# Retrieval scores held on chip for two tiles, attention scores computed with their sign turned, and gather rings of 8 and 8 rows

## The chip, the cores and the metric

The kernel runs on one core of a Trainium2 chip, in float32 throughout. The metric is the device time of one execution in microseconds (us); lower is better. The program is one launch, with five instruction streams written out by hand (SyncE, GpSimd, ScalarE, VectorE, TensorE: SP, POOL, ACT, DVE, PE below) that meet through semaphores.

## The reference

One layer (DEPTH is 1) over 1,024 tokens of width 1,024:

```
u = rmsnorm(h);  proj = u @ w_in
  A: 8 query heads on 2 key heads, window of 2 chunks, sinks, ALiBi
     e = exp(scores - m), m = max(max(scores), sink); probs = e / (sum(e) + exp(sink - m))
  B: causal conv, Mamba-2 chunked scan over 16 heads, gated norm
  C: 8 heads, own chunk and 8 previous ones, bias by relative distance, softmax
h += concat(norm(A), norm(B), norm(C)) @ w_out
h += peer(rmsnorm(h))
h += sigmoid(rmsnorm(h) @ w_gate) * (p @ w_proj)

peer(u):                                    # 8 retrieval heads
  q = u @ w_query;  sc = q . sub_keys       # (token, head, 2, 128)
  top 16 of each side; 16 x 16 sums; best 16 of these -> 16 expert numbers
  gates = softmax(best scores)
  out = sum_e gelu(u . expert_u[e]) * gate_e * expert_v[e]
```

Each token so picks 128 experts, and for each one row of `peer_u` and one of `peer_v` (4 KB each) must be read: 1,024 x 128 x 2 rows of 4 KB, 1.07 GB.

## The kernel before, in words

Tokens stand on the 128 partitions, so there are 8 tiles of 128 tokens, and the dense work goes in 4 groups of 2 tiles. The whole order is one list of steps (`whole_program`), which every engine walks, doing its own part of each step:

- `before_slots` (line 288): the dense front of group 0 (projections, attention A and C, scan B, output projection), the queries of units 0 and 1, and the retrieval of heads 0 and 1.
- 1,068 **slots** (`slot_steps`, line 234). Slot n gathers one row of `peer_u` per token (`gather_u`, line 925: one indirect DMA of 128 rows, 512 KB), takes its product with the normalised tile (`dot`, line 1703; the multiply-reduce is line 1709), and gathers the value row of slot n - 44 (`gather_v`, line 939). PE adds value rows into PSUM four at a time (`values`, line 2147; the matmuls are line 2165, 16 of them for four rows), in slots 47, 51, 55 and so on. Within every 16 slots six `top` steps on DVE find the experts of the head two ahead, and `s_in` on SP fetches that head's scores.
- Beside the slots (`beside_slots`, line 296) lie the dense fronts and queries of groups 1, 2 and 3 (slots 11 to 222, 222 to 474, 474 to 726), spread by a table of costs, and after slot 740 the output gates of each tile.

**The rings.** Rows of `peer_u` land in a ring of RU = 7 rows of SBUF, rows of `peer_v` in a ring of RV = 12. POOL issues all gathers in the order of the slots: in each slot one of u, then one of v. `gather_u(n)` waits until the product of slot n - 7 is taken; `gather_v(n)` until the four rows that hold the place of row n are summed (`v_free` counts fours). When the dense work is done the space of the weights is free, and from u row 735 and v row 696 (`GROW_U`, `GROW_V`; both near slot 735 to 740) the rings are larger by MORE_U = 6 and MORE_V = 4 rows. `front_gone` (line 917) makes POOL wait there for the last query scores to be copied and their DMA to have landed.

**The scores.** `q_s` is one unit (two heads) of a tile's query products: PE multiplies them into one PSUM bank, ACT copies the bank to `k.sc` (line 1219), SP writes it to DRAM (`keep_scores`, line 792), and later reads one head at a time back into one of two buffers of `s_in` (`scores_in`, line 798), after waiting until the head two before is done with. DVE's `top` steps 0 and 1 work on `s_in` (lines 1644 to 1648, then line 1657 and on).

**The start.** In `before_slots` DVE first waits for the tile read back from DRAM and forms the normalised tile in PSUM (`keep_un`, line 1701), then does `top` for heads 0 and 1, each followed by the exponential of the gates on ACT (`g_exp`, line 1225) and their division (`g_norm`); only then come the dots of slot 0. On ACT the copies of query unit 1 (lines 1033, 1212, 1219) come before `g_exp(0)`. POOL's first gather waits for the expert numbers of head 0.

**Attention.** For both A and C, DVE adds the bias to the scores and takes the row's maximum in one instruction (lines 1471 and 1505), waits for itself, turns the sign of the maximum with a small instruction (lines 1476 and 1509), and ACT takes exp(score + negated maximum) (lines 1071 and 1087); PE then transposes the result (lines 1947 and 1991). In group 0 no gather runs yet; in groups 1 to 3 this lies beside the slots.

Of the kernel before, what the change touches and what calls it, by code (L numbers as in the profile page):

```python
# [8 lines left out]
ALU = mybir.AluOpType  # L9
# [28 lines left out]
GT = 2  # L38
# [3 lines left out]
RU, RV, Q = 7, 12, 4  # L42
# [3 lines left out]
GROW_U, GROW_V = 735, 696  # L46
# [187 lines left out]
def slot_steps(n):  # L234
# [10 lines left out]
    if k + 1 < TILES * PH and s == 8:  # L245
        out.append(("s_in", k + 1))
# [199 lines left out]
class Trunk:  # L446


    def __init__(self, nc, ctx, io):
# [48 lines left out]
        self.a_max = sb("a_max", [P, GT, A_HEADS])  # L498
# [3 lines left out]
        self.c_max = sb("c_max", [P, GT, C_HEADS])  # L502
# [22 lines left out]
        self.sc = in_yT(1024, 1024).rearrange("p (b n) -> p b n", n=UNIT)  # L525
# [51 lines left out]
        self.s_in = sb("s_in", [P, 2, 2 * PK])  # L577
# [3 lines left out]
        self.cand = sb("cand", [P, TOPK, TOPK])  # L581
# [4 lines left out]
        self.hot = sb("hot", [P, 2 * TOPK, TOPK])  # L586
        self.halves = sb("halves", [P, 2, TOPK])
# [15 lines left out]
        self.scores = dram("scores", (TILES * PH, P, 2 * PK))  # L603
# [9 lines left out]
        for g in range(GROUPS):  # L613
# [17 lines left out]
        self.sc_here = [sem(f"scores{b}_in") for b in range(2)]  # L631
# [4 lines left out]
        self.sc_out = [sem(f"scores{b}_out") for b in range(2)]  # L636
        (self.consts_in, self.row_in, self.consts_made, self.a_dist, self.ext_made,
         self.ext_out, self.skew_out, self.skew_cut, self.far_made, self.a_bias_full, self.sub_here, self.rows_ready,
         self.qk_ready, self.zeroed, self.steps_made, self.row_gain_in, self.act_link, self.dve_link, self.w_free, self.n1_root,
         self.n1_rs, self.xn_full, self.sq_sum, self.rooted, self.hn_full, self.a_neg_full, self.a_p_full, self.se_full, self.se_exp,  # L640
         self.pv_done, self.c_neg_full, self.c_p_full, self.yn_root, self.yn_rs, self.yn_full, self.bn_root, self.bn_rs, self.bn_full,
# [6 lines left out]
            "consts_in row_in consts_made a_dist ext_made "  # L648
            "ext_out skew_out skew_cut far_made a_bias_full sub_here rows_ready "
            "qk_ready zeroed steps_made row_gain_in act_link dve_link w_free n1_root "  # L650
            "n1_rs xn_full sq_sum rooted hn_full a_neg_full a_p_full se_full se_exp "
            "pv_done c_neg_full c_p_full yn_root yn_rs yn_full bn_root bn_rs bn_full "
# [58 lines left out]
def sync_program(nc, sp, k, io):  # L711
# [77 lines left out]
    def score_no(t, u):  # L789
        return t // GT * GT * QUERY_UNITS + u * GT + t % GT  # L790

    def keep_scores(t, u):
        copied(("q_s", t, u))
        n = score_no(t, u)
        sp.dma_start(k.scores[t * PH + 2 * u:t * PH + 2 * u + 2].rearrange("h p n -> p h n"),
                     k.sc[:, n % 2, :].rearrange("p (h n) -> p h n", h=2)).then_inc(k.sc_out[n % 2], 16)

    def scores_in(kk):
        n = score_no(kk // PH, kk % PH // 2)
        sp.wait_ge(k.sc_out[n % 2], (n // 2 + 1) * 16)  # L800
        if kk >= 2:
            sp.wait_ge(k.idx_full, kk - 1)
        sp.dma_start(k.s_in[:, kk % 2, :], k.scores[kk]).then_inc(k.sc_here[kk % 2], 16)

# [12 lines left out]
    def gate_weights():  # L817
        for lt in range(GT):
            filled(("q_s", LAST - GT + 1 + lt, QUERY_UNITS - 1))
            sp.wait_ge(k.sc_out[lt], 16 * GROUPS * QUERY_UNITS)  # L820
# [24 lines left out]
    for step in whole_program(LATER["SP"]):  # L845
# [26 lines left out]
        elif kind == "n2" and (at[0] + at[1]) % GT == 0:  # L872
            keep_tiles(at[0] // GT)
        elif kind == "q_s":
            keep_scores(*at)
        elif kind == "s_in":
            scores_in(*at)
        elif kind == "un_in":
            stream_in(*at)
# [1481 lines left out]
```

## Time and profile before

| | |
|---|---|
| median of 3 runs | 3,662.83 us (3,650.51 to 3,663.44) |
| the profiled execution's own time | 3,658.07 us |
| its span, first to last instruction | 3,656.3 us |
| busy share of the span: PE, DVE, ACT, POOL | 70%, 60%, 22%, 54% |
| moved by DMA | 1,291.23 MB, mean 353 GB/s |
| first gather issued | 321 us from the start |

The durations below are from the profiled execution, whose own time is 1.8 us over its span and 4.8 us under the median of the runs. "Busy" on POOL is the time in which it issues a gather; the transfer goes on after it. A wait "remote" is one whose releaser the trace doesn't tell. The DMA share of a stretch is the mean time of packets over 16 DMA engines; packets overlap a little, so it can be somewhat over 1.

### The profile page before, as it was taken

The page shows a single profiled execution, that of the slowest core. Times are in us where ns is not written, and L with a number is a line of the kernel's source. Part 1 is how long each engine was busy: PE and PEld are TensorE (multiplying, and loading weights), DVE is VectorE, ACT ScalarE, POOL GpSimd, SP SyncE. Part 2 cuts the span into 40 slices and gives each one's busy share as a digit, 9 for nine tenths or more (in the row PEclk, how much of TensorE's full clock was granted, in tenths as well). Part 3 has the DMA queues.
Part 4 walks back from the last instruction along what each step waited for, and adds up shares of the span by engine and source line. Part 5 has one row for each costly group of instructions (what it writes and reads, how often), then busy time and mean ns, then how long its engine had stood idle before and what let it go on. Part 6 is the DMA issues. An engine that isn't in the chain of part 4 may idle for free.

```text
span 3656.3 us, 34248 instructions
## 1 busy us (share of the span) xinstructions
PE 2543.5 (70%) x11010; PEld 1225.9 (34%) x11010; DVE 2196.3 (60%) x5390; ACT 821.2 (22%) x2006; POOL 1966.4 (54%) x2064
## 2 busy tenths in 40 slices
PE   8998776866878667767768757666773546555556
PEld 5754344532333445232333434332230111111111
DVE  1336866666565766586556666576665666665740
ACT  3432233222122222221122222231121111111110
POOL 0002544555555555556565555566556766666764
PEclk9999887778989877868889876777896767767777
DMA  4437998899999998989999998999999999999996
GB/s 176 149 125 290 379 344 323 293 373 362 420 419 420 353 353 320 354 319 396 420 418 420 356 359 314 346 362 381 412 400 418 419 378 392 389 380 384 389 363 259
DMA packets 352232, 1291.23 MB, mean 353 GB/s; under 512 B 39048, under 2 KB 61744, under 8 KB 333368
## 3 DMA queue, kind: packets, MB, share of 16 engines
q0 software_dynamic: 294912, 1073.87, 75.5%
q1 hardware_dynamic: 57144, 215.17, 15.2%
q8 instruction: 91, 1.49, 0.2%
q14 instruction: 85, 0.70, 0.1%
HBM read 1268.28 MB, written 24.15 MB: 353 GB/s over the span
## 4 chain that ended last, share of the span: by engine, by line
PE 29%; DVE 16%; issue 16%; DMA 13%; another core or an unknown queue 12%; POOL 11%; ACT 4%; POOLq 0%; DVEq 0%; SPq 0%; ACTq 0%
DVE u_ring L1709 7%; DMA u_ring<-peer_u,idx_u 6%; PE ps L2165 6%; DMA v_ring<-peer_v,idx_v 5%; POOL v_ring L950 5%; PE ps L1894 5%; PE ps L2098 4%; POOL u_ring L936 4%; PE ps L2013 3%; PE ps L2087 2%; POOL front L936 1%; PE ps L1981 1%; PE ps L2196 1%; PE ps L2005 1%
## 5 line engine op out<-in xcount | busy, mean ns | idle before, releaser
L936 POOL DMA_INDIRECT u_ring<-peer_u,idx_u x889 | 850.1, 956 | 1104.4 <-DVE dots L1709 541.8
L1709 DVE CUSTOM_DVE_ANT_0 u_ring<-u_ring,ps 128x1024 f32<-128x1024 f32 x889 | 1062.4, 1217 | 303.0 <-DMA u_ring<-peer_u,idx_u 200.1
L950 POOL DMA_INDIRECT v_ring<-peer_v,idx_v x940 | 903.0, 961 | 444.8 <-issue 266.9
L2165 PE MATMUL ps<-v_ring,spread 128*32 128x512 f32 x3760 | 694.8, 784 | 420.0 <-DMA v_ring<-peer_v,idx_v 235.4
L1894 PE MATMUL ps<-front 128*128 128x512 f32 x1024 | 463.4, 605 | 29.2 <-issue 27.6
L2165 PEld LDWEIGHTS ps<-v_ring,spread 128*32 128x32 f32 x3760 | 137.9, 131 | 805.2 <-issue 801.7
L1894 PEld LDWEIGHTS ps<-front 128*128 128x128 f32 x1024 | 193.9, 193 | 289.9 <-issue 289.6
L2098 PE MATMUL ps<-front 128*128 128x512 f32 x512 | 236.6, 613 | 25.3 <-issue 24.7
L2013 PE MATMUL ps<-front 128*128 128x256 f32 x768 | 192.0, 404 | 6.4 <-issue 4.0
L1709 DVE CUSTOM_DVE_ANT_0 front<-front,ps 128x1024 f32<-128x1024 f32 x135 | 161.0, 1217 | 54.6 <-DMA front<-peer_u,idx_u 45.4
L2013 PEld LDWEIGHTS ps<-front 128*128 128x128 f32 x768 | 151.2, 203 | 50.2 <-issue 29.4
L2196 PE MATMUL ps<-front 128*128 128x512 f32 x256 | 127.5, 649 | 44.1 <-issue 40.1
L936 POOL DMA_INDIRECT front<-peer_u,idx_u x135 | 129.9, 963 | 49.4 <-issue 38.1
L2098 PEld LDWEIGHTS ps<-front 128*128 128x128 f32 x512 | 97.6, 195 | 161.4 <-issue 160.2
L2087 PE MATMUL ps<-front 128*128 128x512 f32 x256 | 123.3, 639 | 34.9 <-issue 34.9
L2165 PE MATMUL ps<-front,spread 128*32 128x512 f32 x336 | 83.3, 870 | 81.8 <-issue 46.0
L1505 DVE CUSTOM_DVE_ANT_0 front<-ps,front 128x640 f32<-128x640 f32 (+2 forms) x64 | 42.1, 657 | 138.0 <-PE ps L1981 75.6
L950 POOL DMA_INDIRECT front<-peer_v,idx_v x84 | 79.2, 942 | 57.0 <-remote 33.9
L1991 PE MATMUL ps<-ident,front 128*128 128x128 f32 x240 | 53.9, 363 | 74.1 <-ACT front L1087 69.2
L1981 PE MATMUL ps<-front 64*128 64x128 f32 x480 | 87.5, 338 | 14.7 <-issue 7.3
L2196 PEld LDWEIGHTS ps<-front 128*128 128x128 f32 x256 | 51.5, 208 | 123.9 <-issue 123.2
L1075 ACT ACTIVATE front<-ps 128x512 f32<-128x512 f32 (+2 forms) x94 | 54.3, 577 | 168.8 <-remote 113.4
(259 smaller groups left out, 3118.3 us busy)
## 6 DMA issues: line engine op xcount, KB each, us to landing
front<-weight_blocks SPq DMA_DIRECT2D x140, 1024.0 KB
v_ring<-peer_v,idx_v POOLq DMA_INDIRECT x940
u_ring<-peer_u,idx_u POOLq DMA_INDIRECT x889
front<-x SPq DMA_DIRECT2D x16, 512.0 KB
scores<-front SPq DMA_DIRECT2D x32, 256.0 KB
s_in<-scores SPq DMA_DIRECT2D x64, 128.0 KB
front<-c_bias_all SPq DMA_DIRECT2D x32, 192.0 KB
front<-keys_turned SPq DMA_DIRECT2D x4, 1024.0 KB
```

The source lines that it names most:

```text
L936: nc.gpsimd.indirect_dma_start(row, None, io["peer_u"][0], bass.IndirectOffsetOnAxis(ap=k.idx_u[:, t % 2, j:j + 1], axis=0)).then_inc(here ...
L950: nc.gpsimd.indirect_dma_start(row, None, io["peer_v"][0], bass.IndirectOffsetOnAxis(ap=k.idx_v[:, m % 2, column:column + 1], axis=0)).the ...
L1075: act_fn((k.pT_a if key[0] == "a_t" else k.pT_c)[:, no % 2, 0:n, :], ps[:, 0:n * P].rearrange("p (k n) -> p k n", n=P), ACT.Copy).then_inc ...
L1709: nc.vector.tensor_tensor_reduce(out=row, in0=row, in1=k.un_ps, scale=1.0, scalar=0.0, op0=ALU.mult, op1=ALU.add, accum_out=k.dots[:, t % ...
L1894: last = mm(ps, k.uT[:, half * WCH + c, cols(t)], w[:, c, :], start=(half == 0 and c == 0), stop=(half == 1 and c == WCH - 1))
L1981: last = mm(ps[:, n * P:(n + 1) * P], k.qT_c[side, i // 2, cols(t)], k.kT_c[side, i // 2, kt % 6, :], start=True, stop=True)
L1991: last = turn(ps[:, j * P:(j + 1) * P], k.c_logits[:, (first + n) % 2, at:at + P], ident)
L2013: last = mm(ps[:, 0:NG], w[:, j, c % 2 * P:(c % 2 + 1) * P], k.uT[:, j, :], start=(j == 0), stop=(j == DCH - 1))
L2087: last = mm(ps, k.uT[:, c, cols(t)], w[c // WCH][:, c % WCH, :], start=(c == 0), stop=(c == DCH - 1))
L2098: last = mm(ps, k.yT[:, k.o_chunks[part] + j, cols(t)], w[:, j, :], start=(part == 0 and j == 0), stop=(part == 3 and j == WCH - 1))
L2165: last = mm(k.acc_ps[32 * j:32 * j + 32, half * 512:(half + 1) * 512], centres[:, at:at + 32], row[:, half * 512:(half + 1) * 512], start= ...
L2196: last = mm(ps[:, half * 512:(half + 1) * 512], k.fT[:, c, :], k.wg[:, c, half * 512:(half + 1) * 512], start=(c == 0), stop=(c == DCH - 1))
```

## The change

1. Scores: `k.sc`, `s_in`, the DRAM tensor `scores`, `keep_scores`, `scores_in`, the `s_in` steps and the semaphores around them go. ACT copies each unit into `k.scores`, a buffer of SBUF for two whole tiles (2 x 8 heads x 256 values, 16 KB of each partition), and `top` works on it in place. ACT's copy for tile t waits until DVE has taken the same heads of tile t - 2. `cand` now shares the memory of `hot`.
2. Rings: 8 rows for u, 8 for v, u grows at row 736. v grows at row 696 as before.
3. Attention: the query gains, the ALiBi bias, the relative bias and the sinks are turned in sign, so the scores come negated, DVE takes the minimum, which is what ACT adds; ACT scales by -1. The small sign instructions go.
4. Start: `top` and `g_exp` of head 0 come right after query unit 0, ahead of `keep_un` and of unit 1's copies on ACT; then `top` and `g_exp` of head 1, then both `g_norm`.

```diff
-RU, RV, Q = 7, 12, 4
+RU, RV, Q = 8, 8, 4
-GROW_U, GROW_V = 735, 696
+GROW_U, GROW_V = 736, 696
@@ slot_steps
-    if k + 1 < TILES * PH and s == 8:
-        out.append(("s_in", k + 1))
@@ before_slots
-    out = front_steps(0) + query_steps(0, [0]) + [("un_in", 0), ("s_in", 0), ("s_in", 1), ("un", 0)] + query_steps(0, [1])
-    for k in range(2):
-        out += [("top", k, i) for i in range(6)] + [("g_exp", k), ("g_norm", k)]
-    return out + [("s_in", 2)]
+    tops = [[("top", k, i) for i in range(6)] + [("g_exp", k)] for k in range(2)]
+    return (front_steps(0) + query_steps(0, [0]) + [("un_in", 0)] + tops[0] + query_steps(0, [1])
+            + [("un", 0)] + tops[1] + [("g_norm", 0), ("g_norm", 1)])
@@ Trunk
-        self.s_in = sb("s_in", [P, 2, 2 * PK])
+        self.scores = sb("scores", [P, 2, PH, 2 * PK])
-        self.cand = sb("cand", [P, TOPK, TOPK])
+        self.cand = self.hot[:, 0:TOPK, :]
-        self.scores = dram("scores", (TILES * PH, P, 2 * PK))
@@ sync_program: the steps q_s and s_in do nothing there any more
-    def keep_scores(t, u):
...
-    def scores_in(kk):
...
@@ gpsimd_program, front_gone
-            pool.wait_ge(k.sc_out[lt], 16 * GROUPS * QUERY_UNITS)
@@ scalar_program
-            act_fn(k.a_bias[:, i, :], k.dist[:], ACT.Copy, scale=-slope).then_inc(k.a_bias_full, 1)
+            act_fn(k.a_bias[:, i, :], k.dist[:], ACT.Copy, scale=slope).then_inc(k.a_bias_full, 1)
@@ scalar_program, c_s (a_s and a_o alike)
-        act.wait_ge(k.c_neg_full, o + 1)
+        copied(("c_s", g, half, n))
-        act_fn(part, part, ACT.Exp, bias=k.c_neg[:, lt, i:i + 1], accum_out=...)
+        act_fn(part, part, ACT.Exp, bias=k.c_neg[:, lt, i:i + 1], scale=-1.0, accum_out=...)
@@ scalar_program, q_s
-        if o:
-            act.wait_ge(k.sc_out[t % GT], o * 16)
-        act_fn(k.sc[:, t % GT, :], ps, ACT.Copy).then_inc(copied_, 1)
+        if t >= 2:
+            act.wait_ge(k.scores_taken, (t - 2) * PH + 2 * u + 2)
+        act_fn(k.scores[:, t % 2, 2 * u:2 * u + 2, :], ps.rearrange(...), ACT.Copy).then_inc(copied_, 1)
@@ vector_program, scale_gains: the sinks too
+        ts(k.sink, k.sink, -1.0, None, ALU.mult).then_inc(k.sink_turned, 1)
@@ vector_program, c_s (a_s alike)
-            out=k.c_logits..., scalar=NEG, op0=ALU.add, op1=ALU.max, accum_out=k.c_max[:, lt, i:i + 1]).then_inc(copied_, 1)
-        dve.wait_ge(copied_, b.done)
-        ts(k.c_neg[:, lt, i:i + 1], k.c_max[:, lt, i:i + 1], -1.0, None, ALU.mult).then_inc(k.c_neg_full, 1)
+            out=k.c_logits..., scalar=-NEG, op0=ALU.add, op1=ALU.min, accum_out=k.c_neg[:, lt, i:i + 1]).then_inc(copied_, 1)
@@ vector_program, top
             if step == 0:
-                dve.wait_ge(k.sc_here[kk % 2], (kk // 2 + 1) * 16)
-            part = k.s_in[:, kk % 2, step * PK:(step + 1) * PK]
+                copied(("q_s", t, head // 2))
+            part = k.scores[:, t % 2, head, step * PK:(step + 1) * PK]
...
+            if step:
+                last.then_inc(k.scores_taken, 1)
```

## Rows read from the trace of the kernel before

**Rows 1.** The page: the span, and the two DMA queues that carry data.

```profile
span 3656.3 us, 34248 instructions
...
q0 software_dynamic: 294912, 1073.87, 75.5%
q1 hardware_dynamic: 57144, 215.17, 15.2%
```

**Rows 2.** The page: the chain that ended last, by engine and by line.

```profile
PE 29%; DVE 16%; issue 16%; DMA 13%; another core or an unknown queue 12%; POOL 11%; ACT 4%; POOLq 0%; DVEq 0%; SPq 0%; ACTq 0%
DVE u_ring L1709 7%; DMA u_ring<-peer_u,idx_u 6%; PE ps L2165 6%; DMA v_ring<-peer_v,idx_v 5%; POOL v_ring L950 5%; PE ps L1894 5%; PE ps L2098 4%; POOL u_ring L936 4%; PE ps L2013 3%; PE ps L2087 2%; POOL front L936 1%; PE ps L1981 1%; PE ps L2196 1%; PE ps L2005 1%
```

**Rows 3.** Busy time by stretch: start:end, length, PE, PEld, DVE, ACT, POOL busy, PEclk, DMA share, GB/s.

```profile
300.00:900.00 600.00, 445.19 (x1991) 248.43 (x1990) 411.34 (x1054) 171.51 (x427) 314.16 (x326) 0.81 0.90 342
900.00:2100.00 1200.00, 875.23 (x3991) 439.22 (x3989) 754.69 (x1858) 281.23 (x696) 682.40 (x715) 0.84 0.97 383
2100.00:2400.00 300.00, 203.72 (x1074) 120.89 (x1077) 189.52 (x488) 78.02 (x195) 166.32 (x175) 0.75 0.92 344
2400.00:3630.00 1230.00, 722.82 (x2870) 237.49 (x2862) 743.53 (x1739) 176.86 (x413) 799.26 (x834) 0.74 0.99 388
```

**Rows 4.** DMA issues: out<-in, queue, count, KB each.

```profile
scores<-front SPq DMA_DIRECT2D x32, 256.0 KB
s_in<-scores SPq DMA_DIRECT2D x64, 128.0 KB
```

**Rows 5.** The timeline around the first gather, some instructions of it.

```profile
302.64 0.60 ACT L1219 ACTIVATE front<-ps 128x512 f32<-128x512 f32 x1 [0.39 <-PE ps L2124]
...
309.69 1.29 DVE L1701 SCALAR_TENSOR_TENSOR ps<-tile_io,rs,gain_row 128x1024 f32<-128x1024 f32 x1 [27.06 <-DMA tile_io<-stream]
...
310.90 0.29 DVE L1644 MAX8 top<-s_in 128x8 f32<-128x128 f32 x1
...
313.84 0.60 ACT L1033 ACTIVATE front<-ps 128x512 f32<-128x512 f32 x1 [9.70 <-PE ps L1894]
...
321.23 1.09 POOL L936 DMA_INDIRECT u_ring<-peer_u,idx_u  x1 [315.78 <-DVE idx_u L1684]
...
334.11 1.21 DVE L1709 CUSTOM_DVE_ANT_0 u_ring<-u_ring,ps 128x1024 f32<-128x1024 f32 x1
```

**Rows 6.** Groups by line, all engines: busy us, mean ns, idle before.

```profile
L1991 PE MATMUL ps<-ident,front 128*128 128x128 f32 x240 | 53.9, 363 | 74.1 <-ACT front L1087 69.2 <-DVE c_max L1505 3.1 <-issue 1.8
...
L1509 DVE TENSOR_SCALAR c_neg<-c_max 128x1 f32<-128x1 f32 x64 | 9.8, 154 | 2.2
```

**Rows 7.** The timeline where the rings grow.

```profile
2736.16 0.60 ACT L1219 ACTIVATE front<-ps 128x512 f32<-128x512 f32 x1 [1.34 <-PE ps L2124]
...
2740.49 0.94 POOL L936 DMA_INDIRECT front<-peer_u,idx_u  x1 [8.56 <-DMA scores<-front]
```

**Rows 8.** Waits: who for whom, us in total, times, longest.

```profile
POOL u_ring L936 <- DVE dots L1709: 541.8, 212, 12.0
...
DVE u_ring L1709 <- DMA u_ring<-peer_u,idx_u: 200.1, 124, 4.5
...
POOL v_ring L950 <- remote: 137.3, 47, 5.4
...
POOL v_ring L950 <- PE ps L2165: 40.0, 15, 11.2
```

**Rows 9.** Line 950 alone, from the start: (x) is the value gathers issued.

```profile
0.00:600.00 600.00, 52.01 (x55) 0.90 0.67 251
...
0.00:2700.00 2700.00, 654.44 (x680) 0.83 0.89 345
```

**Rows 10.** Line 2165 alone, from the start: (x) is its matmuls, 16 for four rows.

```profile
0.00:600.00 600.00, 32.24 (x185) 6.35 (x186) 0.90 0.67 251
...
0.00:2700.00 2700.00, 452.06 (x2672) 90.95 (x2672) 0.83 0.89 345
```

**Rows 11.** The timeline of POOL: one wait for a free value row.

```profile
1544.76 0.94 POOL L950 DMA_INDIRECT v_ring<-peer_v,idx_v  x1 [11.18 <-PE ps L2165]
```

More of the change, by code:

```diff
@@ L1070, in a_s @@
             part = k.a_logits[:, o % 2, side, 0:n]
-            act_fn(part, part, ACT.Exp, bias=k.a_neg[:, lt, i:i + 1], accum_out=k.a_sum[:, lt, i:i + 1]).then_inc(k.a_p_full, 1)
+            act_fn(part, part, ACT.Exp, bias=k.a_neg[:, lt, i:i + 1], scale=-1.0, accum_out=k.a_sum[:, lt, i:i + 1]).then_inc(k.a_p_full, 1)
     def copy_turned(key, no, n):
@@ L1079, in a_o @@
         part = k.a_sink[:, t % GT, :]
-        act_fn(part, part, ACT.Exp).then_inc(k.se_exp, 1)
+        act_fn(part, part, ACT.Exp, scale=-1.0).then_inc(k.se_exp, 1)
     def c_s(g, half, n):
@@ L1084, in c_s @@
         o, lt = (g * 2 + half) * 8 + n, t % GT
-        act.wait_ge(k.c_neg_full, o + 1)
+        copied(("c_s", g, half, n))
         part = k.c_logits[:, o % 2, 0:len(c_keys(t)) * P]
-        act_fn(part, part, ACT.Exp, bias=k.c_neg[:, lt, i:i + 1], accum_out=k.c_sum[:, lt, i:i + 1]).then_inc(k.c_p_full, 1)
+        act_fn(part, part, ACT.Exp, bias=k.c_neg[:, lt, i:i + 1], scale=-1.0, accum_out=k.c_sum[:, lt, i:i + 1]).then_inc(k.c_p_full, 1)
     def x_copy(g, c):
@@ L1215, in q_s @@
         _, ps, copied_ = filled(("q_s", t, u))
-        o = t // GT * QUERY_UNITS + u
-        if o:
-            act.wait_ge(k.sc_out[t % GT], o * 16)
-        act_fn(k.sc[:, t % GT, :], ps, ACT.Copy).then_inc(copied_, 1)
+        if t >= 2:
+            act.wait_ge(k.scores_taken, (t - 2) * PH + 2 * u + 2)
+        act_fn(k.scores[:, t % 2, 2 * u:2 * u + 2, :], ps.rearrange("p (h n) -> p h n", h=2), ACT.Copy).then_inc(copied_, 1)
     def g_exp(kk):
@@ L1465, in a_s @@
             dve.wait_ge(k.ext_out, 32)
+            dve.wait_ge(k.sink_turned, 1)
         if lt == 0 and p == 0:
@@ L1495, in far_bias @@
         chain.link(nc.vector.memset(far, 0.0))
-        nc.vector.memset(far[CHUNK:P, 0:CHUNK], NEG).then_inc(k.far_made, 1)
+        nc.vector.memset(far[CHUNK:P, 0:CHUNK], -NEG).then_inc(k.far_made, 1)
     def c_s(g, half, no):
-        b, ps, copied_ = filled(("c_s", g, half, no))
+        _, ps, copied_ = filled(("c_s", g, half, no))
         if half == 0 and no == 0:
@@ L1505, in c_s @@
         nc.vector.tensor_tensor_reduce(
[L1506 to L1509 removed]
+            out=k.c_logits[:, o % 2, 0:n], in0=ps[:, 0:n], in1=k.c_bias[:, i % 2, C_KEYS - n:], scale=1.0, scalar=-NEG,
+            op0=ALU.add, op1=ALU.min, accum_out=k.c_neg[:, lt, i:i + 1]).then_inc(copied_, 1)
     def c_o(g, half):
@@ L1647, in sixteen_best @@
         chain.link(nc.vector.max(vals[:, 8:16], scratch))
-        chain.link(nc.vector.max_index(idx[:, 8:16], vals[:, 8:16], scratch))
+        return nc.vector.max_index(idx[:, 8:16], vals[:, 8:16], scratch)
     def top(kk, step):
         if step < 2:
+            t, head = divmod(kk, PH)
             if step == 0:
-                dve.wait_ge(k.sc_here[kk % 2], (kk // 2 + 1) * 16)
-            part = k.s_in[:, kk % 2, step * PK:(step + 1) * PK]
-            sixteen_best(k.top[:, step, :], k.top_i[:, step, :], part, part)
+                copied(("q_s", t, head // 2))
+            part = k.scores[:, t % 2, head, step * PK:(step + 1) * PK]
+            last = sixteen_best(k.top[:, step, :], k.top_i[:, step, :], part, part)
+            if step:
+                last.then_inc(k.scores_taken, 1)
+            else:
+                chain.link(last)
         elif step == 2:
+            dve.wait_ge(k.scores_taken, kk + 1)
             chain.link(nc.vector.tensor_copy(k.top_f[:], k.top_i[:]))
-            chain.link(tt(k.cand[:], k.top[:, 0, :].unsqueeze(2).broadcast_to([P, TOPK, TOPK]),
+            chain.link(tt(k.cand, k.top[:, 0, :].unsqueeze(2).broadcast_to([P, TOPK, TOPK]),
                           k.top[:, 1:2, :].broadcast_to([P, TOPK, TOPK]), ALU.add))
@@ L1662, in top @@
                 dve.wait_ge(k.gexp_full, kk)
-            flat = k.cand[:].rearrange("p a b -> p (a b)")
-            sixteen_best(k.best[:], k.best_i[:], flat, flat)
+            flat = k.cand.rearrange("p a b -> p (a b)")
+            chain.link(sixteen_best(k.best[:], k.best_i[:], flat, flat))
         elif step == 4:
```

61 lines of the change are left out of this document (18 added, 43 removed).

## The prediction

> **What bounds the kernel now.** I began with the DMA queues, since the problem reads 1.07 GB of expert rows whatever the kernel does. The gathers' queue is busy for 75.5% of the span and the queue of everything else for 15.2% [rows 1]; together that is 91%, and nearly nothing moves before the first gather at 321 us [rows 5]. So I read the stretches next: in the 3,330 us from 300 on, the DMA share is 0.97 and 0.99 in two stretches that make 2,430 us, and 0.90 and 0.92 in the other 900 us [rows 3]. No engine is near that: PE is busy for 73% of the second stretch, DVE for 63%, POOL for 57%. The chain of waits says the rest: no engine or line holds most of it; PE has 29%, DVE 16%, DMA 13%, POOL 11% [rows 2]. This is a pipeline close to its transfer limit, whose engines wait in turn for each other through the two rings. What the reader should see in the waits is who runs ahead. POOL waits 541.8 us for DVE to free a u row, and 177.3 us, in 62 waits, for a free v row (137.3 + 40.0; I read "remote" as PE too, since `gather_v` waits mainly for `v_free`) [rows 8]. POOL is thus mostly ahead and held by the rings: the rings' depth is what covers the engines' unevenness.
>
> **The start.** The copy of the first scores ends at 302.64 + 0.60 = 303.24 us, and `top` of head 0 starts at 310.90, after the write to DRAM, the read back and `keep_un`, which comes first on DVE [rows 5]. In the new order and without the round trip, `top` waits for that copy alone and starts 7.7 us earlier. From its start to the first gather is 321.23 - 310.90 = 10.3 us, the same instructions as before. The dots, at 334.11, need both `top`s, `keep_un` (1.29) and both norms as before, so they move as far. Price: -7.7 us, between 0 (if something I don't see holds the first dots) and -7.7. What is moved ahead of other work: `g_exp(0)` on ACT now stands before the copies of query unit 1, the first of which ran at 313.84. ACT would wait for `top` 0 until about 313.3 and then load a table and take the exponential, so that copy is late by 1 to 2 us. PE is then still multiplying the unit's second tile, so I take nothing, with 2 us as the bad end. `keep_un` behind `top` 0 costs nothing, as its tile had landed by 309.69 and only the dots want it.
>
> **The scores' transfers.** Gone are 32 writes of 256 KB and 64 reads of 128 KB, 16.8 MB [rows 4]. Their queue spent 15.2% of 3,656 us on 215.17 MB [rows 1], 2.58 us per MB, so they are worth 43.4 us of the 16 engines' time. It is time on the path only where the transfers are the limit. I take the two stretches above 0.95, 2,430 of 3,330 us or 73%: -32 us, between 0 (the room goes into waits) and -43. SP loses its waits for these scores too; the weight loads queued behind them are not seen to be late, so nothing is added.
> The Trainium skill ("DMA: Bandwidth & Descriptors", "Where 436 GB/s comes from") says that between HBM and SBUF a core's share of the memory, about 358 GB/s, binds; by that the 16.8 MB would be 47 us, all on the path. The trace does not agree that this is the ceiling: it holds 388 GB/s for 1,230 us [rows 3].
>
> **New waits.** ACT's copy of tile t's unit waits for DVE to have taken the same heads of tile t - 2. By the order of the steps the closest case is tile 7, unit 3: its copy is in slot 725, the `top` that it waits for in slot 724; for tile 5 it is 473 against 468, for all others more. PE, which fills the bank, is mostly in the same slot as DVE, so I take 0, with one slot (3 us) as the bad end. Behind it on ACT are only the last queries' copies, and POOL, which wants the last for growing the rings. `top` itself runs on the same shapes in place; `cand` in `hot` is reused in DVE's own order: 0.
>
> **Where the rings grow.** POOL waits 8.56 us until 2740.49 for the last scores to land, while their copy ended at 2736.16 + 0.60 [rows 7]. Without that DMA it may go on some 3.4 us sooner: -3.4, between 0 and that.
>
> **Attention.** 64 sign instructions of 154 ns go in C [rows 6], and 32 small ones in A. They are 9.8 us of DVE in C, on an engine that is not the limit, but each also stands between the maximum and the exponential, for which PE waits 69.2 us in all [rows 6]. Where PE is waiting each removed link pays once; I take half of the 9.8, -5 us, between 0 and -12. The other new forms (a minimum for a maximum, a scale of -1) read and write the same, and I cost them at nothing.
>
> **The rings.** u goes from 7 to 8 rows, v from 12 to 8, and at the growth to 14 and 12 where there were 13 and 16. How many v rows are in use before? At the ends of the stretches 0:600, 0:900 and so on to 0:2700, eight samples, I take the gathers issued less a quarter of the matmuls (16 for four rows): 55 - 185/4 = 9 rows in the first and 680 - 2672/4 = 12 in the last [rows 9, 10]; the six between give 9, 4, 5, 8, 6, 8. In 3 of 8 more than 8 rows are held, so POOL would stand there. With 172 fours to issue before the growth that is some 65 stops; priced as today's average v wait, 177.3/62 = 2.9 us, they make 187 us of standing [rows 8]. That is the upper end; the lower is 0, since POOL stands for u rows anyway. A stop is also a stop for the u row behind it in POOL's queue, so two consumers can starve. What it costs is the part that is on the path. The lines of value rows are 10% of the chain (DMA 5%, POOL 5%), all of DMA and POOL 24% [rows 2]: 19 to 45 us. I take the middle, +32. Against it, DVE waits 200.1 us for u rows to land [rows 8]; an eighth row for seven may spare a seventh of that, 28.6 us, of which again a quarter is on the path: -7, between 0 and -29. The rings together: +25.
>
> **Sum.** -7.7 - 32 - 3.4 - 5 + 25 = -23 us. The profiled execution took 3,658.1 us, so 3,635; that execution was 4.8 us under the median of the runs, 3,662.8, against which this is -0.8%. A measurement of this kernel can tell about 0.5% (18 us) from no change.
>
> **Rivals.**
> *The value ring becomes the bound (slower).* PE does its dense work in long blocks: once POOL stood 11.18 us for a v row even with twelve [rows 11]. With eight there are only two fours: one being summed, one on its way; a block of PE then stops all gathers, the u rows too, and the transfers run dry. Half of the 187 us on the path would give 3,658 - 48 + 94 = 3,704. Against it: the 541.8 us that POOL waits for DVE now are cover. It decides from a net cost of the rings of 71 us on (3,681). Chance 0.20.
> *The savings go into waits.* In the stretches at 0.90 the transfers are not the limit; if the others are held by the engines as well, the 32 us shrink to 10, with the start, the attention, the growth and 16 us for the rings: 3,658 - 26 + 16 = 3,648, no difference. For it speaks that no engine or queue has a majority of the chain. Chance 0.23.
> *The transfers bind everywhere and the rings cost nothing.* Fewer rows in the queue land sooner, so eight rows carry what twelve did, and the full 43 us come off: 3,658 - 60 = 3,598. For it: the samples with 4 to 6 rows held lie in stretches as fast as the others. It is also where the skill's 358 GB/s would lead (above). Chance 0.15.
> *The forecast*, 0.42: 3,635, with 3,615 to 3,655 as its own range.
>
> **How the numbers follow.** Faster by over 0.5% means under 3,644.5: the third rival and 0.36 of the forecast, 0.51. Slower, over 3,681: 0.18 of the first rival. Within 0.5%: the second rival and the remains, 0.31. The range for 8 in 10 leaves out the far half of the first rival and the far part of the third: 3,590 to 3,700.
>
> **What the profile after would show.** First gather near 313.6 and first dot near 326.4; if not, the start's step is wrong. The second queue at about 198 MB, and no wait of DVE for scores. POOL's wait of 8.56 at the growth near 5. POOL's waits for v rows well above 177 us, and those for u rows below 542; if the sum of both stays and PE and DVE don't wait longer for landed rows, the rings cost nothing. If DMA's share falls in the stretches that stood at 0.97 and 0.99, the first rival is at work; if it stays and they get shorter, the saving was real. No wait of ACT's line 1219 for DVE over 3 us. The forecast is wrong if the stretch between first gather and growth, 2,419 us now, gets longer.

## The result, and the profile after

The kernel after takes 3,529.5 us (median of 10 runs), the kernel before 3,662.6 beside it on the same chip: ratio 0.9637, 95% interval [0.9614, 0.966], or -133 us. The forecast was 3,635, and its range ended at 3,590. Even the fastest rival, 3,598, stands 68 us above the result.

The page of the kernel after, whose profiled execution took 3,535.4 us, against [rows 1, 2]:

```profile
span 3533.6 us, 33949 instructions
...
q0 software_dynamic: 294912, 1073.87, 77.4%
q1 hardware_dynamic: 39224, 198.38, 14.2%
...
PE 25%; POOL 21%; issue 17%; DMA 13%; DVE 12%; another core or an unknown queue 9%; ACT 3%; SPq 0%; POOLq 0%; DVEq 0%; ACTq 0%
POOL v_ring L919 9%; POOL u_ring L905 8%; DMA v_ring<-peer_v,idx_v 8%; PE ps L2137 6%; PE ps L1866 6%; DVE u_ring L1681 5%; DMA u_ring<-peer_u,idx_u 4%; PE ps L2070 3%; PE ps L1985 2%; POOL front L905 2%; PE ps L2059 2%; POOL front L919 2%; PE ps L1953 1%; PE ps L1963 1%
```

The second queue has lost its 16.8 MB, as worked out. In the chain POOL rose from 11% to 21%, and PE and DVE fell. The busy time by stretch, to be set beside [rows 3] (the last stretch is longer there):

```profile
300.00:900.00 600.00, 459.03 (x2079) 251.37 (x2078) 429.53 (x1078) 168.71 (x423) 330.37 (x341) 0.84 0.92 358
900.00:2100.00 1200.00, 889.85 (x4221) 463.90 (x4221) 797.93 (x1952) 305.79 (x761) 726.69 (x758) 0.84 0.99 394
2100.00:2400.00 300.00, 216.67 (x1093) 115.61 (x1093) 217.04 (x510) 80.45 (x195) 191.09 (x197) 0.75 0.96 365
2400.00:3450.00 1050.00, 578.78 (x2326) 187.26 (x2326) 647.52 (x1512) 146.45 (x334) 685.87 (x720) 0.74 0.99 391
```

In the same 1,200 us from 900 on, POOL issues 758 gathers where it issued 715, PE does 230 more matmuls, and the DMA share rises from 0.97 to 0.99. The rings are smaller and the transfers keep up better. Who waits for whom (in all, times, longest), beside [rows 8]:

```profile
PE ps L2137 <- DMA v_ring<-peer_v,idx_v: 445.0, 95, 17.3
DVE u_ring L1681 <- DMA u_ring<-peer_u,idx_u: 379.7, 218, 7.5
POOL v_ring L919 <- PE ps L2137: 347.3, 91, 14.7
...
POOL v_ring L919 <- remote: 181.4, 77, 5.1
...
POOL u_ring L905 <- DVE dots L1681: 68.9, 94, 6.0
```

The first of these lines in the kernel before:

```profile
PE ps L2165 <- DMA v_ring<-peer_v,idx_v: 235.4, 58, 15.4
```

POOL stands 528.7 us for value rows (177.3 before) and 68.9 us for u rows (541.8 before): the v ring is now what holds it, as forecast, but the two together fell from 719.1 to 597.6 us. PE and DVE wait longer for rows to land, 445.0 and 379.7 us where it was 235.4 and 200.1, and the kernel is faster all the same: something else that held them has gone. The start and the growth, beside [rows 5, 7]:

```profile
296.58 0.29 DVE L1610 MAX8 top<-scores 128x8 f32<-128x128 f32 x1 [20.81 <-ACT scores L1187]
306.93 1.93 POOL L905 DMA_INDIRECT u_ring<-peer_u,idx_u  x1 [301.48 <-DVE idx_u L1656]
319.36 1.22 DVE L1681 CUSTOM_DVE_ANT_0 u_ring<-u_ring,ps 128x1024 f32<-128x1024 f32 x1
...
2611.75 0.94 POOL L905 DMA_INDIRECT front<-peer_u,idx_u  x1 [0.30 <-issue]
```

From the first gather to the growth it is 2611.75 - 306.93 = 2,304.8 us, before 2,419.3: -114.5. Ahead of the first gather it is -14.3, and behind the growth +6.1 (921.9 against 915.8). So nearly all of the gain lies between, where the rings of 8 and 8 are at work, and the parts on scores and attention too; only the experiments can tell them apart.

### The profile page after: what moved, and what is told of

It is laid out like the page before. It is cut to its first block, busy times and chain, and to the rows that moved or that the text cites. A ratio compares the mean times of both kernels' runs of the same rounds, so it can differ in the third digit from the quotient of the medians.

```text
span 3533.6 us, 33949 instructions
## 1 busy us (share of the span) xinstructions
PE 2474.8 (70%) x11010; PEld 1206.1 (34%) x11010; DVE 2188.6 (62%) x5295; ACT 821.3 (23%) x2006; POOL 1969.9 (56%) x2064
## 4 chain that ended last, share of the span: by engine, by line
PE 25%; POOL 21%; issue 17%; DMA 13%; DVE 12%; another core or an unknown queue 9%; ACT 3%; SPq 0%; POOLq 0%; DVEq 0%; ACTq 0%
POOL v_ring L919 9%; POOL u_ring L905 8%; DMA v_ring<-peer_v,idx_v 8%; PE ps L2137 6%; PE ps L1866 6%; DVE u_ring L1681 5%; DMA u_ring<-peer_u,idx_u 4%; PE ps L2070 3%; PE ps L1985 2%; POOL front L905 2%; PE ps L2059 2%; POOL front L919 2%; PE ps L1953 1%; PE ps L1963 1%
## 5 line engine op out<-in xcount | busy, mean ns | idle before, releaser
L1681 DVE CUSTOM_DVE_ANT_0 u_ring<-u_ring,ps 128x1024 f32<-128x1024 f32 x898 | 1078.6, 1217 | 439.5 <-DMA u_ring<-peer_u,idx_u 379.7
L919 POOL DMA_INDIRECT v_ring<-peer_v,idx_v x912 | 873.4, 958 | 778.0 <-PE ps L2137 347.3
L905 POOL DMA_INDIRECT u_ring<-peer_u,idx_u x898 | 866.2, 965 | 618.3 <-DVE idx_u L1656 302.1
L2137 PE MATMUL ps<-v_ring,spread 128*32 128x512 f32 x3648 | 640.0, 805 | 562.6 <-DMA v_ring<-peer_v,idx_v 445.0
L1866 PEld LDWEIGHTS ps<-front 128*128 128x128 f32 x1024 | 193.3, 193 | 266.4 <-issue 266.1
L2137 PE MATMUL ps<-front,spread 128*32 128x512 f32 x448 | 101.4, 916 | 141.4 <-DMA front<-peer_v,idx_v 98.6
L1985 PEld LDWEIGHTS ps<-front 128*128 128x128 f32 x768 | 148.6, 199 | 47.0 <-issue 26.4
L919 POOL DMA_INDIRECT front<-peer_v,idx_v x112 | 106.3, 949 | 92.7 <-remote 58.3
L2070 PEld LDWEIGHTS ps<-front 128*128 128x128 f32 x512 | 96.6, 192 | 132.3 <-issue 132.3
L905 POOL DMA_INDIRECT front<-peer_u,idx_u x126 | 119.8, 950 | 38.4 <-issue 36.0
L1963 PE MATMUL ps<-ident,front 128*128 128x128 f32 x240 | 53.8, 361 | 67.1 <-ACT front L1056 48.8
L1215 ACT ACTIVATE front<-ps,consts 128x128 f32<-128x128 f32 x200 | 55.0, 382 | 166.9 <-remote 109.6
L1953 PEld LDWEIGHTS ps<-front 64*128 64x128 f32 x480 | 78.6, 247 | 44.7 <-issue 39.6
```

Source lines behind the costliest of these rows:

```text
L905: nc.gpsimd.indirect_dma_start(row, None, io["peer_u"][0], bass.IndirectOffsetOnAxis(ap=k.idx_u[:, t % 2, j:j + 1], axis=0)).then_inc(here ...
L919: nc.gpsimd.indirect_dma_start(row, None, io["peer_v"][0], bass.IndirectOffsetOnAxis(ap=k.idx_v[:, m % 2, column:column + 1], axis=0)).the ...
L1215: act_fn(dst[:, c, :], ps[:, c * P:(c + 1) * P], ACT.Copy, scale=gains[:, c:c + 1]).then_inc(copied_, 1)
L1681: nc.vector.tensor_tensor_reduce(out=row, in0=row, in1=k.un_ps, scale=1.0, scalar=0.0, op0=ALU.mult, op1=ALU.add, accum_out=k.dots[:, t % ...
L1866: last = mm(ps, k.uT[:, half * WCH + c, cols(t)], w[:, c, :], start=(half == 0 and c == 0), stop=(half == 1 and c == WCH - 1))
L1953: last = mm(ps[:, n * P:(n + 1) * P], k.qT_c[side, i // 2, cols(t)], k.kT_c[side, i // 2, kt % 6, :], start=True, stop=True)
```

## The experiments

Every ratio is to the kernel before on the same chip, with its 95% interval; 0.01 is 37 us.

### The parts

**Rings alone**: the kernel before with

```diff
-RU, RV, Q = 7, 12, 4
+RU, RV, Q = 8, 8, 4
-GROW_U, GROW_V = 735, 696
+GROW_U, GROW_V = 736, 696
```

> The kernel before with rings of 8 and 8 (u grows at row 736) and nothing else of the change. Theory R (the rings give the gain: with four value rows fewer POOL runs less far ahead, its unbroken runs of gathers get shorter, and PE and DVE are halted less while it issues): 3,560 to 3,590 us, at least half of the 133 us. Theory S (the scores' round trip held the pipeline): 3,650 to 3,690, as my prediction priced the rings at +25. Theory A (start and attention give it): as S.

Measured: 0.9731 [0.9702, 0.976]. The part that was to cost 25 us gives 99.

**Round trip**: the kernel after, in which each unit's scores are written to DRAM from `k.scores` and each head's read back to the same place, with the waits of before.

```diff
+        sp.dma_start(k.kept[t * PH + 2 * u:t * PH + 2 * u + 2].rearrange("h p n -> p h n"),
+                     k.scores[:, t % 2, 2 * u:2 * u + 2, :]).then_inc(k.kept_out[n % 2], 16)
+        sp.dma_start(k.scores[:, kk // PH % 2, kk % PH, :], k.kept[kk]).then_inc(k.kept_in[kk % 2], 16)
```

> The kernel after, with each unit's scores written to DRAM and each head's read back in place, with the waits on SyncE, ScalarE and VectorE that the kernel before had; rings, attention and order at the start stay as after. Theory S: 3,600 to 3,640 (70 to 110 us of the gain lost). Theory R: 3,540 to 3,575 (the 32 to 43 us of transfers at most). First gather some 5 us later than after.

Measured: 0.9736 [0.9706, 0.9765], so 0.010 or 36 us over the kernel after (22 to 50 by the two intervals). Its first gather stands at 315.7 us, 8.7 later than after, which the forecast counted under the start; some 27 us are left for the transfers, where it had 32.

**Old start** (the old `before_slots` in the kernel after; the scores still stay in SBUF) and **old attention** (the kernel after with `a_max` and `c_max`, the sign instructions and the positive scales of before):

> The kernel after with the order of steps before slot 0 as it was (keep_un first, query unit 1 ahead of head 0's selection on ScalarE, each norm behind its exponential). The scores stay on chip, so the selection starts when keep_un is done, near 295 to 300 us. All theories: 3,530 to 3,545; more than 15 us would say that the start is worth more than the 7.7 us of the prediction.

> The kernel after with attention scores in their former sign: maximum, wait, the small sign instruction, then the exponential; the sinks get one multiplication by 1 in place of -1. My step: +5 us, 3,530 to 3,545. Theory A (the shorter link from scores to exponential lets PE's dense work run ahead of the value rows and is worth tens of us): 3,560 to 3,600.

Measured: 0.9657 [0.9621, 0.9692] and 0.9691 [0.9666, 0.9716], which is 7 and 20 us over the kernel after. The first is within the noise; its first gather stands at 314.8 us, 7.9 later than after. The attention is worth more than the 5 us taken (20 us, with 12 either way). The rings alone give 0.027 and what is added to them 0.009, while these three single parts, each taken back from the kernel after, make 0.017. They may overlap, though the 0.008 between is hardly more than the noise.

### Which ring, and how short

**u 7, v 8** and **u 11, v 8** (the kernel before with `RU, RV, Q = 7, 8, 4` and `11, 8, 4`):

> The kernel before with the v ring cut from 12 to 8 rows and the u ring left at 7. Theory V (the short v ring itself helps: it stops POOL's long runs): ratio to before 0.965 to 0.985, near the 0.973 of rings 8 and 8. Theory U (the eighth u row gives the gain, the short v ring costs): ratio 1.00 to 1.02.

> The kernel before with all 19 rows as 11 for u and 8 for v (u grows at row 737). Theory U: u rows are worth more than v rows, ratio 0.945 to 0.965, better than 8 and 8. Theory V: three more u rows change little, ratio 0.965 to 0.98, or lose a part, as POOL's runs get longer again.

Measured: 0.9759 [0.973, 0.9787] and 0.9698 [0.9647, 0.9749]. The whole gain of the rings is the *shorter* value ring, -89 us where +32 was forecast. The eighth u row adds 0.003, within the noise and near my -7 us.

**Lead of 4** (the kernel after, POOL held as by a v ring of 4) and **late lead of 8** (behind the growth POOL is held as by 8 rows in place of 12):

```diff
-            pool.wait_ge(k.v_free, (n - RV) // Q + 1)
+            pool.wait_ge(k.v_free, (n - RV) // Q + 2)
...
-            pool.wait_ge(k.v_free, (n - RV - MORE_V) // Q + 1)
+            pool.wait_ge(k.v_free, (n - RV) // Q + 1)
```

> The kernel after, where POOL up to the growth asks for one four of value rows more to be summed before it fetches the next: it is held as by a v ring of 4. If shorter were always better (theory V without limit), at or under after's ratio of 0.964; theory that a depth between is best: 0.99 to 1.05, since a four's rows then can't be under way while the last one is summed.

> The kernel after, where also behind the growth POOL is held by 8 value rows and not 12. The gain of the change stopped at the growth: both kernels take about 820 us from u row 736 on. Theory V: the late stretch gets shorter too, ratio 0.955 to 0.96. Theory U: the late stretch has u rows enough and loses or stays: 0.963 to 0.975.

Measured: 1.2635 [1.2595, 1.2674] and 0.9696 [0.9665, 0.9727]. A lead can be too short (POOL then waits 1,630.7 us for PE), and behind the growth 8 rows cost 22 us. So "a shorter lead costs" holds in both places, and yet going from 12 to 8 rows ahead of the growth gave 89 us. Something else is bought there.

**Late v 16** (the kernel after with `MORE_U, MORE_V = 2, 8`):

> The kernel after with the late rings cut otherwise: behind the growth u 10 and v 16 rows in place of 14 and 12. The v lead of 8 kept there cost 0.006, and TensorE waited for v rows in the last section (slots 736 to 1023), which is the one that did not get shorter with the change. If the late v lead is what binds there: 0.960 to 0.963 of the time before. If the u ring binds there as well: 0.965 to 0.972.

Measured: 0.9657 [0.9626, 0.9688], no better than the kernel after.

### What the shorter ring buys

The trace of before held it. PE's timeline during one block of value matmuls:

```profile
1503.42 1.05 PE L2165 MATMUL ps<-v_ring,spread 128*32 128x512 f32 x6
1506.29 0.59 PE L2165 MATMUL ps<-v_ring,spread 128*32 128x512 f32 x1 [1.82 <-issue]
1508.39 0.59 PE L2165 MATMUL ps<-v_ring,spread 128*32 128x512 f32 x1 [1.51 <-issue]
1511.19 1.01 PE L2165 MATMUL ps<-v_ring,spread 128*32 128x512 f32 x1 [2.21 <-issue]
1514.00 1.01 PE L2165 MATMUL ps<-v_ring,spread 128*32 128x512 f32 x1 [1.79 <-issue]
1516.79 1.01 PE L2165 MATMUL ps<-v_ring,spread 128*32 128x512 f32 x1 [1.78 <-issue]
1519.60 1.01 PE L2165 MATMUL ps<-v_ring,spread 128*32 128x512 f32 x1 [1.80 <-issue]
1521.69 1.94 PE L2165 MATMUL ps<-v_ring,spread 128*32 128x512 f32 x4 [1.08 <-issue]
```

Sixteen matmuls take 20 us, and the idle time in front of each ends by "issue": PE waits for nothing that the profile shows. POOL meanwhile issues gathers without a pause (the last two of 28 in a row, which began at 1482.4, and then its first wait):

```profile
1515.00 0.94 POOL L936 DMA_INDIRECT u_ring<-peer_u,idx_u  x1 [0.30 <-issue]
1516.25 0.94 POOL L950 DMA_INDIRECT v_ring<-peer_v,idx_v  x1 [0.30 <-issue]
1522.69 0.94 POOL L936 DMA_INDIRECT u_ring<-peer_u,idx_u  x1 [5.50 <-DVE dots L1709]
```

DVE is held in the same place. Each of these steps of the selection waits for nothing but the DVE step before it:

```profile
1506.50 0.42 DVE L1644 MAX8 best<-cand 128x8 f32<-128x256 f32 x1
1511.20 0.09 DVE L1645 MATCH_VALUE_LOAD best_i<-best,cand 128x8 f32 x1 [4.28 <-remote]
...
1513.30 0.09 DVE L1646 MATCH_VALUE_LOAD cand<-best,cand 128x8 f32 x1 [1.60 <-issue]
...
1516.10 0.43 DVE L1647 MAX8 best<-cand 128x8 f32<-128x256 f32 x1 [2.31 <-remote]
```

I call such gaps halts, and count those of PE: over 0.6 us, ahead of a matmul that has nothing to wait for. This is a lower bound, as gaps that end with a wait as well, and DVE's, aren't in it (DVE's gaps of over 0.6 us within a selection make 23 us more in before, 9 in after, 3 in the paced kernel). The table has the halts from first gather to u row 736, those behind that row, and the length of the first of these stretches:

| kernel | halts, us | halts behind, us | length, us | ratio |
|---|---|---|---|---|
| before | 81 | 117 | 2,422 | 1 |
| u 7, v 8 | 24 | 62 | 2,371 | 0.976 |
| rings alone | 20 | 61 | 2,350 | 0.973 |
| after | 15 | 74 | 2,305 | 0.964 |
| flights bounded | 75 | 110 | 2,445 | 1.003 |
| pauses | 43 | 126 | 2,415 | 0.994 |
| drained | 85 | 132 | 2,545 | 1.029 |
| paced | 0 | 125 | 2,267 | 0.954 |

The expectations further down give the halts of a whole execution: 196 us in before, 89 in after. Each length is of one execution, the chips differ (the kernel before took 3,663 to 3,688 us on them), and the profiled execution of u 7, v 8 was 26 us over its own median; so the ratios decide, and lengths under 30 us apart tell nothing.

A halt isn't lost time wherever it stands. Behind row 736, where the DMA share is 0.99, before has 117 us of halts and takes 913 us, after has 74 us and takes 922. The late lead of 8 has 4 us of halts there and takes 957.

The last four are experiments on the kernel before, with its rings of 7 and 12; three theories stood: unbroken runs of gathers halt the engines (V1), a deep backlog of transfers costs (V2), value rows issued later are better by their place (V3).

**Flights bounded**: POOL also waits, before u row n, until row n - 4 has landed. **Pauses**: two short memsets on POOL before every fourth slot.

```diff
+        if BEHIND <= n < GROW_U:
+            _, landed, count = k.u_slot(n - 4)
+            pool.wait_ge(landed, count)
...
+            if BEHIND <= at[0] < GROW_U and at[0] % 4 == 0:
+                for _ in range(2):
+                    idle.link(nc.gpsimd.memset(k.idle[:], 0.0))
```

> The kernel before with its rings of 7 and 12; for slots 44 to 734 GpSimd also waits, before u row n, until u row n-4 has landed, so that at most about 8 gathers are in flight while the v rows keep their lead of 12. So far the shorter v ring alone gave 0.976, with its lead of 8 rows. Theory V2 (the backlog in flight is what costs: landings of 14 to 20 us in the tail, which fell with the shorter ring): 0.97 to 0.985, and the tail of the u landings falls. Theory V1 (long unbroken runs of gathers halt TensorE and VectorE with nothing to wait for): the waits cut the runs, so 0.97 to 0.985 too, with the halts (196 us of TensorE before) near 90. Theory V3 (what helps is that v rows come later, close to their use, and leave the queue to u rows): no gain, 0.995 to 1.01. My own forecast blind, by which a shorter lead only costs: 1.00 to 1.02.

> The kernel before with its rings of 7 and 12; between slots 44 and 735 GpSimd runs two short memsets in a chain before every fourth slot, which breaks up its unbroken runs of gathers and changes neither the rings nor what may be in flight. V1 (unbroken runs halt the two engines): the halts fall from 196 us and the time to 0.975 to 0.99, and the memsets are paid from idle time. V2 (backlog in flight): the bound on flights is as before, so 0.997 to 1.01, with the halts down or not. V3 (place of the v rows): 0.997 to 1.01.

Measured: 1.0029 [1.001, 1.0049] and 0.9935 [0.9914, 0.9956]. Fewer gathers in flight bring nothing, against V2: by the times of the packets some 5.5 are in flight in before, 4.3 here, and 6.2 in the paced kernel, the fastest. The pauses, which leave rings and flights alone, give 24 us with half of the halts gone: V1, though weaker than expected. From its issue to its first matmul a value row takes 22.9 us on the mean in before and 22.1 with the pauses, so V3 doesn't explain their gain. But it is 17.3 with u 7, v 8 and 18.7 in the paced kernel, so how much of the gains of those two comes from later value rows isn't shown.

**Stand-alone**, twice. PE runs 128x512 matmuls and DVE a chain of products (in the second kernel ACT a chain too); POOL issues 32 gathers of 128 rows in each of several ways.

> Leaves out the whole computation (the output is zeros) and measures the halts by themselves: TensorE runs matmuls of 128x512 and VectorE a chain of 128x1024 products, in four phases, while GpSimd is idle in the first, issues 32 gathers of 128 rows in one unbroken run in the second, in runs of 8 with a wait for their landing in the third, and with at most 4 in flight in the fourth. V1: in the second phase instructions of both engines stand 1 us and more apart after the first dozen gathers, with nothing to wait for, and in the third and fourth phase they don't. If the gathers' issue as such slows VectorE, its instructions are spread in all of phases 2 to 4 by the same amount. V2, V3: no gap in any phase.

> Leaves out the whole computation (the output is zeros). Again dense work on TensorE (128x512 matmuls), VectorE and ScalarE (chains), in five phases: GpSimd idle; 32 gathers of 4 KB rows in one unbroken run (as in the first such measurement, where TensorE's matmuls stood 1.3 to 2.2 us apart from 35 us into the run until the last row had landed, VectorE's not); 32 gathers with at most 8 in flight; 32 gathers of 64-byte rows in one unbroken run; 32 plain transfers of the same 512 KB from SyncE's queue with GpSimd idle. If GpSimd's unbroken issue is what halts TensorE: gaps in phases 2 and 4, not in 3 and 5. If the full queues are (traffic at 400 GB/s and over for over 30 us): gaps in phases 2 and 5, in 3 only if its traffic is as high, not in 4. If both are needed: in phase 2 alone.

PE in the first one, in the phase of 32 gathers in one run, which began at 144.0 us:

```profile
167.82 11.32 PE L91 MATMUL ps<-rhs,lhs 128*128 128x512 f32 x26
180.44 0.59 PE L91 MATMUL ps<-rhs,lhs 128*128 128x512 f32 x1 [1.29 <-issue]
183.24 1.01 PE L91 MATMUL ps<-rhs,lhs 128*128 128x512 f32 x1 [2.21 <-issue]
186.04 1.01 PE L91 MATMUL ps<-rhs,lhs 128*128 128x512 f32 x1 [1.79 <-issue]
188.14 1.01 PE L91 MATMUL ps<-rhs,lhs 128*128 128x512 f32 x1 [1.09 <-issue]
189.54 10.77 PE L91 MATMUL ps<-rhs,lhs 128*128 128x512 f32 x22 [0.39 <-issue]
```

It is the pattern of before, without any data that PE could wait for. The second kernel, PE in its last two phases: 64-byte rows (445 to 490), and plain transfers with POOL idle (591 to 637):

```profile
445.00:490.00 45.00, 38.97 (x87) 0.95 0.06 6
591.00:637.00 46.00, 46.00 (x108) 1.00 0.93 365
```

The columns after the length are PE busy, granted clock, DMA share and GB/s. With nearly no bytes moving PE loses 6 us; with the same 16.8 MB in plain transfers it loses none. So it is POOL's issue, not the traffic. By phase, with one gather per: 1.28 us in one run, halts from 33 to 35 us on (in both kernels); 1.29 us with at most 8 in flight, halts; 1.25 us of short rows, halts; 1.53 us (at most 4 in flight) and 1.87 us (runs of 8), none. In these two kernels the rate of issue decides, once it has been kept up for that long. It fits that bounding the flights did nothing: 8 in flight don't slow POOL. In the whole kernel the rate alone isn't enough. The 35 us ahead of a halt of before hold 20 to 27 gathers, 23 at the median. The 35 us ahead of any gather of the paced kernel hold 23 at the median too, and it has no halt there. What a halt needs there beside gathers back to back wasn't isolated.

**Drained**, in the kernel before and in the kernel after: once in 16 slots POOL waits for its newest u row.

```diff
+        if BEHIND <= n < GROW_U and n % 16 == 0:
+            _, landed, count = k.u_slot(n - 1)
+            pool.wait_ge(landed, count)
```

> The kernel before with rings of 7 and 12; in slots 44 to 735 GpSimd waits once every 16 slots until the newest u row has landed, so that the queue runs nearly empty every 32 gathers or so (bounding what is in flight, and short pauses, left the halts at 183 and 167 us of 196). If halts come from queues kept full for long: they fall to 60 to 120 us, and against 43 waits of up to 7 us that stand before them the time goes to 0.975 to 0.995. If halts are not what the shorter ring saved: 1.00 to 1.03.

> The kernel after with the same wait every 16 slots. If full queues halt TensorE here too (89 us of halts are left): 0.955 to 0.963 of the time before, better than the kernel after. If the drained queue costs more than the halts: 0.965 to 0.985.

Measured: 1.0287 [1.0236, 1.0338] and 1.0007 [0.9975, 1.0039]. Both ideas missed: behind each wait POOL catches up in a long unbroken run (22 runs of 20 gathers and more where before has 12), so the halts stay, at 85 and 18 us. In the kernel after, 0.037 are lost with hardly a change in the halts: a drained queue has a price of its own.

**Paced**: the kernel before with one memset (362 ns) ahead of every slot, and nothing else; then the same in the kernel after, with two memsets of 234 ns, and with one of 199 ns.

```diff
+            if BEHIND <= at[0] < GROW_U:
+                idle.link(nc.gpsimd.memset(k.idle[:], 0.0))
```

> The kernel before with rings of 7 and 12 and one memset of 128x300 on GpSimd ahead of every slot from 44 to 734, so that a pair of gathers takes at least about 2.9 us in place of 2.50 (0.69 gathers per us at most; the kernel needs 0.60 to 0.64 on the mean). The stand-alone measurements halted TensorE and ScalarE 33 to 35 us into an unbroken run of gathers at 0.80 per us, also with 64-byte rows, never at 0.68 per us, and not beside plain transfers of 412 GB/s. If GpSimd's sustained issue is what halts, and the halts are what the ring of 12 cost: halts below 50 us (196 before) and 0.975 to 0.985, near the 0.976 of the ring of 8. If the halts cost little and the ring of 8 helped otherwise: halts below 50 us and 0.995 to 1.015.

> The kernel after, with two memsets of 128x150 in a chain ahead of every slot from 44 to 735 (a pair of gathers takes about 2.9 us). Halts below 30 us (89 without). If what is left of them costs what the others did: 0.955 to 0.962 of the time before. If GpSimd becomes the bound in the stretches where the queues were full (0.75 gathers per us there): 0.965 to 0.98.

> The kernel after, with one memset of 128x100 ahead of every slot from 44 to 735 (about 2.65 to 2.7 us a pair, 0.75 gathers per us). Halts between the two, 30 to 70 us; 0.958 to 0.964 if halts are what is left to gain, no better than the kernel after (0.964 to 0.968) if a paced GpSimd costs as much as it saves.

Measured: **0.9543 [0.952, 0.9566]**, 0.9846 [0.9826, 0.9866] and 0.9626 [0.9596, 0.9656]. One memset more per slot makes the kernel before 165 us faster, more than the whole change does, and more than either expectation allowed. The halts of the whole execution didn't fall below 50 us as expected: 125 are left, all behind the growth, where nothing was paced. POOL and PE in it, near the place shown of before:

```profile
1504.66 0.94 POOL L937 DMA_INDIRECT u_ring<-peer_u,idx_u  x1 [0.27 <-issue]
1505.91 0.94 POOL L951 DMA_INDIRECT v_ring<-peer_v,idx_v  x1 [0.30 <-issue]
1506.85 0.36 POOL L958 MEMSET idle<- 128x300 f32 x1
1507.48 0.94 POOL L937 DMA_INDIRECT u_ring<-peer_u,idx_u  x1 [0.27 <-issue]
```

```profile
1503.51 1.92 PE L2169 MATMUL ps<-v_ring,spread 128*32 128x512 f32 x16
```

```profile
900.00:2100.00 1200.00, 903.85 (x4316) 471.70 (x4317) 830.89 (x2028) 311.04 (x775) 870.36 (x1149) 0.84 1.01 405
```

A pair of gathers takes 2.82 us in place of 2.50, sixteen value matmuls 1.9 us in place of 20, and the transfers of the middle stretch run at 405 GB/s where they ran at 383 [rows 3]. In the kernel after, a pair takes 3.22 us with two memsets, and POOL itself becomes the bound: it waits 154 us for free rows, 597.6 without them. A pair of 2.79 us gives nothing. There the short value ring had already broken up POOL's runs: 3 of 20 gathers and more ahead of the growth, 12 in before.

## Why the prediction was wrong

- **The rings: the step that failed.** "I take the middle, +32", between 0 and 187. The waits were seen coming but counted too low: POOL now stands 528.7 us for value rows, 351 more than before, where my upper end was 187. What failed for the time is the sign, and the lower end, which I set at 0. POOL ahead of the rings looked like cover that can only help; in the trace it is also what lets POOL issue up to 28 gathers in a row, and the halts come with that. The value ring of 8 alone gave -89 us, with the halts down from 81 to 24. That the ring is what gained is shown by that run; that the halts are the reason is borne out by the pauses and the pace, but no run took all the halts away and left POOL's lead as it was. The price that I worked out may well be in it, hidden. Pacing brings 0.046 with 12 rows and, at nearly the same pace, 0.001 with 8; and the paced kernel after, with all other savings in it, is 0.008 slower than the paced kernel before.
- **What I read past.** "issue" had 16% of the chain [rows 2], as much as DVE, and "another core or an unknown queue" 12%; the prediction names neither. The share of "issue" is no measure of the halts, though: it is 17% after the change and 15% in the paced kernel. The single matmuls in the timeline are what shows them.
- **The sum.** The term of the rings stands against -89 us for the value ring. The rest, -48, lies between the 35 us that the change gives beyond the rings alone and the 63 us of the three single parts. A slip beside it: 3,635 counts from the profiled execution, 3,658.1, and was set against the median of the runs, 3,662.8; from there the same -23 us are 3,640, or -0.6%.
- **The start**, -7.7: the first gather is at 306.9 and not near 313.6, so 14.3 us earlier. The order gives 7.9 of this by the kernel with the old order. The prediction took the end of the first copy as it was, 303.24, and it ended at 296.55; the old attention alone makes the first gather 3.7 us later (310.6). What the new order gives in the time is 7 us, within the noise.
- **The scores**, -32: within the noise of what was measured (36 with some 9 of the start in it). The interval is too wide to tell the forecast's rate for MB on the path from that of its rivals, and the 47 us by the Trainium skill isn't excluded either.
- **The new waits and the growth.** The copy (now line 1187) isn't shown waiting for DVE, as taken; five of its waits, 13.2 us together, have no known releaser. The growth's wait of 8.56 is gone, not down to 5; behind it the time is 6 us longer, so no gain is seen there.
- **Attention**, -5: mis-sized, 20 by its experiment. PE's wait for the exponentials of C fell from 69.2 to 48.8 us [rows 6]:

```profile
L1963 PE MATMUL ps<-ident,front 128*128 128x128 f32 x240 | 53.8, 361 | 67.1 <-ACT front L1056 48.8
```

- **Rivals.** The value ring did become what holds POOL, and the time fell nevertheless: its sign was wrong with mine. The third rival took the rings for free and was nearest; no case let them gain.

## What to carry to other kernels

When PE shows single matmuls 1 to 2 us apart that end by "issue", look at what POOL does at that moment; if it is issuing gathers without a break, spread them before giving them deeper buffers. A small instruction on POOL ahead of each pair was worth more here (4.6%) than the whole change (3.6%). Too slow a pace costs, as it makes POOL the bound (0.985 where it was 0.964). Count the halts where the time is lost: behind the growth, with the DMA engines at 0.99, fewer of them gave nothing. And a ring's depth can have a price of its own: try the shorter one before costing it by its stops.

## What was not expected of the hardware

In a halt the engines don't stop but step. ACT in the second stand-alone kernel starts one instruction each 1.40 us, PE one weight load and one matmul each 2.80 us, until 4 to 5 us behind POOL's last gather; DVE's products of 1.23 us run on undisturbed:

```profile
178.83 0.63 ACT L102 ACTIVATE cb<-ca 128x512 f32<-128x512 f32 x1 [0.77 <-ACT cb L102]
180.23 0.63 ACT L102 ACTIVATE cb<-ca 128x512 f32<-128x512 f32 x1 [0.77 <-issue]
181.63 0.63 ACT L102 ACTIVATE cb<-ca 128x512 f32<-128x512 f32 x1 [0.77 <-ACT cb L102]
```

Short instructions so suffer most, which fits DVE's selection steps of 0.1 to 0.4 us that were held in the kernel before. The Trainium skill ("SBUF — State Buffer", "Who interferes with whom") says of the ports that "PE and ACT never wait on anyone"; the trace shows both slowed beside POOL's gathers, so by that sentence this is another path than those ports. Which one stays open. The Trainium skill ("NOTIFIC — the notification-queue block", "7.1 Overflow: three behaviours, one of which stalls the engine") names one that could: the path that carries the profiler's records holds its sources back rather than lose a record inside its block. All runs of this case, the timed ones too, come with recorded spans and clocks, so none here can tell whether the halts would be there in an execution that records nothing, and the gains of the shorter ring and of pacing are shown for recorded executions alone. Open too is how 81 us of counted halts make 154 us of length from first gather to growth in the paced kernel. DVE's gaps within its selections account for some 20 us; the gathers held up behind PE and DVE, or value rows that come later, may be the rest, which no run shows.
